# Down product of each expert as three single-pass products on split operands, two down-weight buffers for three, and gate/up halves first on ScalarE and VectorE

### Which function is being tuned?

```python
    def block(xb):
        scores = jax.nn.sigmoid(jnp.einsum('td,de->te', xb, w_router).astype(jnp.float32))
        ...
        combine = jnp.zeros((T, N_EXPERTS), jnp.float32).at[jnp.arange(T)[:, None], eidx].set(wsel)
        hg = jnp.einsum('td,edf->tef', xb, w_gate_e)
        hu = jnp.einsum('td,edf->tef', xb, w_up_e)
        hid = jax.nn.silu(hg) * hu * combine[..., None].astype(xb.dtype)
        routed = jnp.einsum('tef,efd->td', hid, w_down_e)
```

### What was edited?

The down weights and the transposed hidden rows are split as gate/up are: ScalarE copies the high parts (`hidT_h`, `dn_h`), VectorE writes the low parts (`hidT_l`, and `dn_l` in place over `dn`), and the down product is three single-pass products. There are two buffers of down weights for three, so the load of down of expert e-2 (not e-1) follows that of gate/up of expert e; it waits for the down product of expert e-4, as before. In an expert's turn ScalarE and VectorE take both halves of gate/up of the next expert first, and then the parts for the down product of the expert before; ScalarE copies output rows out one turn later in its own order. Token number, row number and weight of a list come from one reduction over nine columns and one addition (two VectorE instructions for eight). VectorE waits, ahead of an expert's list, for the scatter of four experts back alone. VectorE has its first nine experts outside the loop, for three.

```diff
-def experts_in_order(eng, expert):
-
-
-    for u in range(3):
+def experts_in_order(eng, expert, apart=0):
+
+
+    for u in range(3 + 6 * apart):
         expert(u, u, 0)
-    with eng.Fori(0, (NEXP - 4) // 6) as i:
+    with eng.Fori(apart, (NEXP - 4) // 6) as i:
...
-        sg = small2("sg", [P, DE])
-        hid = small2("hid", [P, DE])
-        hidT = small2("hidT", [P, 2, P])
-        ixg = [small2(f"ixg{n}", [P, 1], U32) for n in range(6)]
-        ixs = [small2(f"ixs{n}", [P, 1], U32) for n in range(6)]
-        cw = [small2(f"cw{n}", [P, 1]) for n in range(6)]
-        list_parts = small2("list_parts", [P, NLIST])
-        list_token = small2("list_token", [P, 1])
-        list_row = small2("list_row", [P, 1])
-        list_weight = small2("list_weight", [P, 1])
+        sg = sb("sg", [P, DE], F32, at_ws)
+        hidT_h = sb("hidT_h", [P, 2, P], F32R, at_ws + KB)
+        hidT_l = small2("hidT_l", [P, 2, P], F32R)
+        list_index = small2("list_index", [P, 6, 2], U32)
+        list_sum = small2("list_sum", [P, 6, 3])
+        ixg = [list_index[:, n, 0:1] for n in range(6)]
+        ixs = [list_index[:, n, 1:2] for n in range(6)]
+        cw = [list_sum[:, n, 2:3] for n in range(6)]
...
-        dn = [sb(f"dn{b}", [P, 2, D], F32, at) for b, at in enumerate((0, 8 * KB, spot2[0]))]
+        dn = [sb(f"dn{b}", [P, 2, D], F32, 8 * KB * b) for b in range(2)]
+        dn_l = [sb(f"dn_l{b}", [P, 2, D], F32R, 8 * KB * b) for b in range(2)]
+        dn_h = sb("dn_h", [P, 2, D], F32R, spot2[0])
...
-                dn_load(2, 2)
 
                 def next_gu(e, s):
                     wait_in_loop(gu_done, ps_no * NEXP + e - 2)
                     gu_load(e, s % 3)
 
                 def next_dn(e, s):
-                    wait_in_loop(dn_done, ps_no * NEXP + e - 2)
-                    dn_load(e, s % 3)
+                    wait_in_loop(dn_done, ps_no * NEXP + e - 1)
+                    dn_load(e, s % 2)
 
                 next_gu(3, 3)
                 with sp.Fori(0, (NEXP - 4) // 6) as i:
                     for s in range(4, 10):
                         next_gu(6 * i + s, s)
-                        next_dn(6 * i + s - 1, s - 1)
+                        next_dn(6 * i + s - 2, s - 2)
+                next_dn(NEXP - 2, NEXP - 2)
...
-                def high(e, s, i):
-
-                    act.wait_ge(gu_landed[s % 3], ps_no * (32 * turns(s % 3, 3)) + 32 * (among(s, i, 3) + 1))
-                    if s >= 2:
-                        act.wait_ge(gu_done, E0 + e - 1)
-                    for n in range(2):
-                        at = slice(n * HK, (n + 1) * HK)
-                        nc.scalar.activation(gu_h[s % 2][:, :, at, :], gu[s % 3][:, :, at, :], ACT.Copy).then_inc(gu_high, 1)
+                def high(e, s, i, n):
+
+                    if n == 0:
+                        act.wait_ge(gu_landed[s % 3], ps_no * (32 * turns(s % 3, 3)) + 32 * (among(s, i, 3) + 1))
+                        if s >= 2:
+                            act.wait_ge(gu_done, E0 + e - 1)
+                    at = slice(n * HK, (n + 1) * HK)
+                    nc.scalar.activation(gu_h[s % 2][:, :, at, :], gu[s % 3][:, :, at, :], ACT.Copy).then_inc(gu_high, 1)
+
+                def hidden_high(v, s, i):
+
+                    act.wait_ge(hidt_done, E0 + v + 1)
+                    nc.scalar.activation(hidT_h[:, :, :], aux[:, 0, 0:2 * P].rearrange("p (k s) -> p k s", k=2),
+                                         ACT.Copy).then_inc(hidt_ready, 1)
+                    act.wait_ge(dn_landed[s % 2], ps_no * (16 * turns(s % 2, 2)) + 16 * (among(s, i, 2) + 1))
+                    wait_any(act, dn_done, E0 + v)
+                    nc.scalar.activation(dn_h[:, :, :], dn[s % 2][:, :, :], ACT.Copy).then_inc(dn_high, 1)
...
-                        high(u + 1, s + 1, i)
+                        for n in range(2):
+                            high(u + 1, s + 1, i, n)
+                    if s >= 2:
+                        rows_out(u - 2, s - 2, i)
+                    if s:
+                        hidden_high(u - 1, s - 1, i)
                     act.wait_ge(gu_done, E0 + u + 1)
                     nc.scalar.activation(sg[:, :], ps[:, 2, 0:DE], ACT.Silu).then_inc(silu_ready, 1)
                     xgt_hi(T0 + u + 2)
-                    if s:
-                        rows_out(u - 1, s - 1, i)
-                    act.wait_ge(hidt_done, E0 + u + 1)
-                    nc.scalar.activation(hidT[:, :, :], aux[:, 0, 0:2 * P].rearrange("p (k s) -> p k s", k=2),
-                                         ACT.Copy).then_inc(hidt_ready, 1)
 
                 if first:
                     act.wait_ge(slice_done, S + 16)
+                for n in range(2):
+                    high(0, 0, 0, n)
                 xgt_hi(T0 + 1)
-                high(0, 0, 0)
                 experts_in_order(act, expert)
+                rows_out(NEXP - 2, NEXP - 2, 0)
...
+                hidden_high(NEXP - 1, NEXP - 1, 0)
...
-                wait_any(dve, rows_listed, count - 1)
-                at = 8 * (q % 2)
-                nc.vector.tensor_copy(list_parts[:, :], aux[:, 1, at:at + NLIST]).then_inc(list_step, 1)
-                part = [list_parts[:, n:n + 1] for n in range(NLIST)]
-                dve.wait_ge(list_step, 4 * count - 3)
-
-                STT(list_token[:, :], part[1], float(P), part[0], ALU.mult, ALU.add).then_inc(list_step, 1)
-                TT(list_weight[:, :], part[3], part[4], ALU.add).then_inc(list_step, 1)
-                dve.wait_ge(list_step, 4 * count - 1)
-                STT(list_row[:, :], list_token[:, :], float(TOPK), part[2], ALU.mult, ALU.add).then_inc(list_step, 1)
-                nc.vector.tensor_scalar(ixg[q][:, :], list_token[:, :], float(P * NOWHERE), None, ALU.add)
-                TT(cw[q][:, :], list_weight[:, :], part[5], ALU.add).then_inc(list_ready, 1)
-
-            def rows_of(q, count):
-                dve.wait_ge(list_step, 4 * count)
-                nc.vector.tensor_scalar(ixs[q][:, :], list_row[:, :], float(P * NOWHERE * TOPK - 1), None,
-                                        ALU.add).then_inc(rows_listed, 1)
+                at = 16 * (q % 2)
+                nc.vector.tensor_reduce(list_sum[:, q, :], aux[:, 1, at:at + NLIST].rearrange("p (s c) -> p s c", s=3),
+                                        AX.X, ALU.add).then_inc(list_summed, 1)
+                dve.wait_ge(list_summed, count)
+                nc.vector.tensor_scalar(list_index[:, q, :], list_sum[:, q, 0:2], float(NOWHERE), None,
+                                        ALU.add).then_inc(list_ready, 1)
...
+                def hidden_low(v, s):
+
+                    dve.wait_ge(hidt_ready, E0 + v + 1)
+                    TT(hidT_l[:, :, :], aux[:, 0, 0:2 * P].rearrange("p (k s) -> p k s", k=2), hidT_h[:, :, :].bitcast(F32),
+                       ALU.subtract).then_inc(hidt_low, 1)
+                    dve.wait_ge(dn_high, E0 + v + 1)
+                    TT(dn_l[s % 2][:, :, :], dn[s % 2][:, :, :], dn_h[:, :, :].bitcast(F32), ALU.subtract).then_inc(dn_low, 1)
...
                 def expert(u, s, i):
+                    if s >= 3:
+                        wait_any(dve, scattered[s % 2], S0 + 16 * (among(s, i, 2) - 1))
                     list_of((s + 2) % 6, L0 + u + 3)
                     if s < NEXP - 1:
                         onehot_of((s + 3) % 2, u + 3, L0 + u + 2)
-                        low(u + 1, s + 1)
+                        for n in range(2):
+                            low(u + 1, s + 1, n)
+                    if s:
+                        hidden_low(u - 1, s - 1)
                     dve.wait_ge(gu_done, E0 + u + 1)
                     dve.wait_ge(silu_ready, E0 + u + 1)
                     dve.wait_ge(list_ready, L0 + u + 1)
-                    STT(hid[:, :], ps[:, 2, DE:2 * DE], cw[s % 6][:, :], sg[:, :], ALU.mult, ALU.mult).then_inc(hid_ready, 1)
+                    STT(sg[:, :], ps[:, 2, DE:2 * DE], cw[s % 6], sg[:, :], ALU.mult, ALU.mult).then_inc(hid_ready, 1)
                     xgt_lo(T0 + u + 2)
 
-                    if s >= 3:
-                        dve.wait_ge(scattered[s % 2], S0 + 16 * (among(s, i, 2) - (s > 3)))
-                    rows_of((s + 2) % 6, L0 + u + 3)
-
-                experts_in_order(dve, expert)
+                experts_in_order(dve, expert, 1)
+                hidden_low(NEXP - 1, NEXP - 1)
...
                 def down(v, s, i):
 
-                    pe.wait_ge(hidt_ready, E0 + v + 1)
-                    pe.wait_ge(dn_landed[s % 3], ps_no * (16 * turns(s % 3, 3)) + 16 * (among(s, i, 3) + 1))
+                    pe.wait_ge(hidt_low, E0 + v + 1)
+                    pe.wait_ge(dn_low, E0 + v + 1)
                     wait_any(pe, y_ready_x, E0 + v)
                     for c in range(2):
+                        part = slice(c * W, (c + 1) * W)
                         for k in range(2):
```

(53 more changed lines are left out.)

### What does the profiler show before the change?

The page is one execution under the profiler, slowest core; times in us unless marked ns, Lnnn a source line. Parts: engine busy times, 40 slices in busy tenths (PEclk is TensorE's granted clock), DMA queues, the critical chain, the costliest instruction groups (busy, mean ns, idle before and its releaser), DMA issues.

```text
span 1392.5 us, 17035 instructions
## 1 busy us (share of the span) xinstructions
PE 1299.5 (93%) x5805; PEld 990.2 (71%) x5805; DVE 821.1 (59%) x1285; ACT 632.6 (45%) x655; POOL 193.9 (14%) x196
## 2 busy tenths in 40 slices
PE   6999999999999999869999999999999999998970
PEld 5887778778788887757776777766776676675760
DVE  4324454433343466676777677677677677664498
ACT  4321341531334224145565666655665665564221
POOL 2000002000000004121121211211211211221100
PEclk9999999999999999889999999999999999999986
DMA  7221211113332423838999999999999999994961
GB/s 243 91 91 61 90 61 61 61 60 108 105 106 95 170 91 121 323 110 318 361 367 360 355 353 361 344 346 353 349 341 342 348 334 352 355 356 146 372 248 60
DMA packets 82408, 319.17 MB, mean 229 GB/s; under 512 B 16232, under 2 KB 19904, under 8 KB 57408
## 3 DMA queue, kind: packets, MB, share of 16 engines
q1 hardware_dynamic: 57728, 273.69, 53.7%
q0 software_dynamic: 18784, 33.63, 6.5%
q10 hardware_dynamic: 5856, 11.34, 2.3%
HBM read 314.40 MB, written 38.80 MB: 254 GB/s over the span
## 4 chain that ended last, share of the span: by engine, by line
PE 72%; DVE 10%; DMA 10%; ACT 4%; issue 3%; ACTq 1%; SPq 0%; DVEq 0%; POOL 0%; POOLq 0%
PE ps L1604 18%; PE ps L1606 17%; PE ps L1605 17%; PE aux L1895 11%; DMA gu<-in_w_up_e 9%; PE ps L1866 3%; DVE yt L1530 2%; ACT gu_h L980 2%; DMA xg<-x_rows,ixg 1%; DVE gu_l L1472 1%; DVE state L1154 1%; PE aux L1918 1%; PE aux L1684 1%; DVE xgT_l L1438 1%; DMA x_in<-in_x 1%
## 5 line engine op out<-in xcount | busy, mean ns | idle before, releaser
L1472 DVE TENSOR_TENSOR gu_l<-gu,gu_h 128x2048 fp32r<-128x2048 f32 x128 | 288.2, 2292 | 169.1 <-ACT gu_h L980 169.1
L980 ACT ACTIVATE gu_h<-gu 128x2048 fp32r<-128x2048 f32 x128 | 238.1, 1912 | 45.5 <-DMA gu<-in_w_up_e 40.3
L1895 PE MATMUL aux<-dn,hidT 128*128 128x512 f32 x512 | 235.4, 602 | 1.2 <-ACT hidT L1000 1.2
L1604 PE MATMUL ps<-gu_h,xgT_h 128*128 128x512 f32 x512 | 206.9, 404 | 11.3 <-DVE gu_l L1472 5.4
L1050 DVE TENSOR_TENSOR w_l<-raw,w_h 128x2048 fp32r<-128x2048 f32 x41 | 94.0, 2292 | 187.9 <-ACT w_h L736 187.8
L1606 PE MATMUL ps<-gu_h,xgT_l 128*128 128x512 f32 x512 | 201.6, 394 | 0.0
L1605 PE MATMUL ps<-gu_l,xgT_h 128*128 128x512 f32 x512 | 200.8, 392 | 0.0
L736 ACT ACTIVATE w_h<-raw 128x2048 fp32r<-128x2048 f32 x48 | 91.9, 1916 | 181.9 <-PE ps L1606 174.3
L1895 PEld LDWEIGHTS aux<-dn,hidT 128*128 128x128 f32 x512 | 92.1, 190 | 93.2 <-issue 91.8
L986 ACT ACTIVATE y_sb<-aux 128x1024 f32<-128x1024 f32 x64 | 65.7, 1026 | 169.4 <-PE aux L1895 169.4
L699 POOL DMA_INDIRECT y_rows<-y_sb,ixs x64 | 65.1, 1017 | 511.5 <-ACT y_sb L986 381.3
(11 more groups left out here) (322 smaller groups left out, 1979.7 us busy)
## 6 DMA issues: line engine op xcount, KB each, us to landing
gu<-in_w_gate_e SPq DMA_DIRECT2D x64, 1024.0 KB, 7.1
gu<-in_w_up_e SPq DMA_DIRECT2D x64, 1024.0 KB, 16.2
dn<-in_w_down_e SPq DMA_DIRECT2D x64, 1024.0 KB, 15.5
raw<-in_w_in SPq DMA_DIRECT2D x28, 1024.0 KB, 5.0
yt<-y_rows SPq DMA_DIRECT2D x3, 4096.0 KB, 15.4
raw<-in_w_pa SPq DMA_DIRECT2D x4, 1024.0 KB, 5.2
raw<-in_w_pb SPq DMA_DIRECT2D x4, 1024.0 KB, 4.9
raw<-in_w_out SPq DMA_DIRECT2D x4, 1024.0 KB, 4.9
```

The source lines that it names most:

```text
L980: nc.scalar.activation(gu_h[s % 2][:, :, at, :], gu[s % 3][:, :, at, :], ACT.Copy).then_inc(gu_high, 1)
L1472: TT(gu_l[s % 3][:, :, at, :], gu[s % 3][:, :, at, :], gu_h[s % 2][:, :, at, :].bitcast(F32), ALU.subtract).then_inc(gu_low, 1)
L1604: mm(bank, a_h, b_h, start=first, stop=False)
L1895: ins = mm(aux[:, 2 + c, :], hidT[:, k, :], dn[s % 3][:, k, c * W:(c + 1) * W], start=(k == 0), stop=(k == 1))
```

### What were the times without the change?

| what | before |
|---|---|
| time, median of 3 runs (lowest to highest) | 1397.58 us (1396.43 to 1400.85) |
| profiled execution: its time, its span | 1394.2 us, 1392.5 us |
| busy TensorE / VectorE / ScalarE / GpSimd, share of span | 93% / 59% / 45% / 14% |
| mean granted TensorE clock, share of full | 0.968 |
| HBM read and written | 314.40 MB, 38.80 MB |
| chain that ended last, by engine | PE 72%, DVE 10%, DMA 10%, ACT 4%, issue 3% |

### Did it help?

Change in run time: +0.89%.

The changed kernel takes 1406.28 us, median of 5 runs (1405.5 to 1411.47), the kernel before 1396.43 us beside it (1391.21 to 1400.85). The ratio is 1.0089, 95% interval 1.0069 to 1.011: slower by 0.9%, 9.9 us between the medians and 12.5 between the means. TensorE did lose work; the time went to a wait that hardly existed before.

The account below looks back on a forecast made before the run. Memory, through late gate/up landings, was taken as the tighter limit, eating TensorE's 49 us saving: 10.5 us per expert against 10.34, 64 x 0.16 = 10 us more, so 1407 us, range 1380 to 1438, chance of slower 0.52.

Parts of the forecast that it names:

- step on memory: Weight loads: queues already move 354 GB/s, 9.7 us per expert would ask over 370; landings of 14 to 17 us give 10.7 to 11.7.
- TensorE saves 0.77 us per expert, 49 us: Down product on TensorE: twelve single-pass products take 2.8 us for 3.54, so 9.45 us per expert, 49 us over 64 experts.
- VectorE goes to 9.4 us busy per expert and ScalarE to 8.2: Per expert, VectorE goes from 7.5 to 9.4 us with the low parts and less list work, ScalarE from 6.2 to 8.2.
- The loop through both engines: Gate/up, transposes, rows, list, low parts, down, gate/up two experts on, through VectorE and ScalarE: 20.2 us for two experts, 10.1 each.
- The prediction's remark that landings should shorten: Weight loads: a slower pace should shorten the landings somewhat, so 10.5 us per expert was taken.
- Two down buffers make the down weights tight: Down weight loads: with two buffers, the weights are wanted one expert sooner after their issue; no size given.
- The pace of 10.5 us per expert: Whole expert loop: 10.5 us per expert against 10.34 on average before, 64 x 0.16 = 10 us more.
- The strongest way to the other side: Landings shrink once TensorE has slack, both engines hold 10.1 us per expert, about 1383 us; faster in all had chance 0.33.

### Why the prediction's time was right, and its step on memory was not

The kernel got 0.9% slower (1406.3 us; 1407 was forecast, range 1380 to 1438) because GpSimd issues the gather of later rows behind a scatter that waits for ScalarE's copy of an expert's output rows, and the change had made that path longer: the copy now stands behind both halves of the next gate/up, and the scatter instruction itself takes 2.1 us for 1.0. Late gathers then set the pace: gather, 11 to 12 us of landing, transposes, high part of the rows, two halves, copy, scatter, next gather, 21.8 us for two experts in the chain. With GpSimd's order alone changed, the gather ahead of that scatter, the changed kernel took 1376.6 us, 29.7 us less, and the 30 us that TensorE had waited for gathered rows in 600 us were gone. That is the main cause, and it was not the one forecast. The time and the direction came out by luck; the step on memory failed.

- **TensorE saves 0.77 us per expert, 49 us, and most of it is lost.** Held in direction. TensorE went idle for 43 us of 600, where it had been idle for 6. The saving is somewhat smaller than forecast: with the gather ahead TensorE was busy 579.8 us for 60 experts, 9.7 us each, where 9.45 was forecast. With a fourth product put back into the down product, 0.9 us more per expert or 59 us in all, the time rose by only 12.4 us, to 1418.7.
- **VectorE goes to 9.4 us busy per expert and ScalarE to 8.2.** Held: 536.7 / 57 = 9.4 and 456.1 / 57 = 8.0. The loop through both engines, priced at 10.1 us per expert, came close: the kernel ran at 10.0 us per expert once the gathers were out of the way, with VectorE busy 568 of 600 us and TensorE's last 19.5 us of waits in front of the down product, which needs VectorE's low parts.
- **Memory is the tighter limit; weights land 14 to 17 us after issue, and with 18 us of work behind them an expert takes 10.7 to 11.7 us.** This step failed. The up weights landed after 10.3 us and ScalarE never waited for them in the steady stretch. 347 GB/s was no ceiling either: 364 were moved when the gathers went ahead. The prediction's remark that landings should shorten had the right sign, but it credited a slower pace. With GpSimd's order alone changed in the kernel before, the landing fell from 16.2 to 9.9 us while the kernel got faster, to 1387.5 us. The long landing came with GpSimd's order, not with a fast pace.
- **Two down buffers make the down weights tight.** Failed. In the kernel before, two for three left the time at 1394.98 us (ratio 1.0003, interval 0.9985 to 1.002), and the changed kernel shows no wait for them to land.
- **The row traffic was left out of the sum.** The prediction followed gate/up and down but not the copy, the scatter and the gather, though the edit moved the copy by a turn of ScalarE. The pace of 10.5 us per expert that it settled on was the measured one (600 / 57) by luck: a memory limit that wasn't there stood in for a row loop that nobody had priced.
- **The strongest way to the other side, 10.1 us per expert and 1383 us.** This is what the kernel does once the gather is freed (10.0 us, 1376.6 us). Its condition, that landings shrink, was met; it missed that the rows then take over.

Could the copy have stayed early? No: placed between the halves it gave 1431.9 us, and placed where the kernel before had it 1678.2 us, because it waits for the down product and the next down product then waits, through the halves and the low parts, for it. Of the three places of the copy that were measured, the one in the change is the best; GpSimd's order had to follow it.

Which of the two longer steps made the gathers late is argued, not shown, because moving the gather takes both out of its way. Between 640 and 1240 us, on the median, the copy starts 4.5 us behind the start of the rows' high part (3.6 before), and the next gather starts 2.5 us behind the start of the scatter (1.3 before). Over the two experts of the loop the late copy so adds 0.9 us and the longer scatter 1.1 us, at most 0.45 and 0.6 us per expert: the scatter's share is the larger. In the run with the gather ahead, scatters took 1.9 us and gathers 2.8 on average, and it cost nothing visible, because nothing waited for them.

Against the kernel before with the same gather order (1387.5 us) the rest of the change is worth 0.9879 / 0.9949 = 0.993 (the two ratios to the kernel before), 0.7% or some 10 us: that much of the forecast 49 us is real. No run separates the remainder; with the gather ahead TensorE was busy 9.7 and VectorE 9.5 us of each 10.0, so there was little idle time left in either.

### What carries over to other kernels?

When an edit moves an instruction back on one engine, follow what it feeds through the in-order queue of the engine that issues transfers: a gather that needs nothing late can still stand behind a scatter that does. A landing time read from a trace belongs to that trace's order of transfers; before pricing a loop with it, look at what else is in flight, and price every loop that crosses the moved instruction, the small ones for rows too. When an engine is relieved and the time doesn't fall, put the work back in another form: if the time hardly rises, the relief was idle time.

### What did the runs show of the hardware?

**Indirect transfers on GpSimd take twice as long to issue, or more, while VectorE reads two tiles.** In the changed kernel 61 scatters began under a gate/up subtraction and took 2.1 to 2.5 us, and 61 gathers under the down subtraction took 1.4 to 2.24, half of them 2.23 or more; the three of each kind that began with VectorE idle took 1.0 to 1.13. In the kernel before, 115 of 130 began with VectorE idle and took 0.99 to 1.13 us; of four that began within 0.11 us of the start of a gate/up subtraction one took 3.07 and three 1.0. The layout of the index tile, which the change altered too, is not the reason, as the same tile gave both durations: with the copy placed between the halves in the changed kernel, 62 scatters began with VectorE idle and took 1.0 us, and 61 gathers began under a gate/up subtraction and took 2.5 to 2.9. The Trainium skill, "GPSIMD Engine Reference", section "Specifications", says that GpSimd's SBUF interfaces are shared with VectorE and contended by instructions with two SBUF inputs. These traces agree: 1.0 us without such an instruction, and with it mostly 2 to 3 us.

**The landing of plain loads changed with GpSimd's order alone.** The same 1 MB up load took a median of 16.2 us in the kernel before, and 9.9 us there with nothing but the gather ahead of the scatter. In the kernel before, scatter and gather are issued 6.2 and 7.5 us behind the gate load (medians), and two down buffers left both these and the landing as they were (16.1 us). In the changed kernel it was 10.3 us (scatter 7.8 us behind the gate load), with the copy between the halves (6.8 and 8.2 us) 9.5, and with the gather ahead 10.0. The rate doesn't explain it: with the gather ahead in the changed kernel it was the highest, 364 GB/s. Nor does the spacing alone: in the kernel before it stayed nearly the same from expert to expert, while the landing rose from 13 us for the loads issued before 840 us to 17 us for the later ones. What holds the load back was not separated.

**TensorE's clock can turn a long loop into a longer one.** In the run at 1678.2 us, with the copy where the kernel before had it, TensorE was busy 467 of 600 us and the granted clock averaged 0.84, with down matmuls at 0.43 us for 0.23. In the changed kernel it was busy 557 of 600 us there and the clock was 1.00.
